# A diffusion step's first feed-forward with seven quarter products for eight, and its background modulation rows on TensorE

**Profiler page.** The page is one execution under the profiler, slowest core; times in us unless marked ns, Lnnn a source line. Parts: engine busy times, 40 slices in busy tenths (PEclk is TensorE's granted clock), DMA queues, the critical chain, the costliest instruction groups (busy, mean ns, idle before and its releaser), DMA issues.

```text
span 1566.4 us, 26496 instructions
## 1 busy us (share of the span) xinstructions
PE 1538.6 (98%) x10775; PEld 1483.5 (95%) x10775; DVE 1113.9 (71%) x1882; ACT 743.6 (47%) x1236; POOL 287.6 (18%) x344
## 2 busy tenths in 40 slices
PE   8989999999999999999999999999999999999998
PEld 6989788899999999999999899989999999999998
DVE  5657877866779746665467999988688468568453
ACT  3435555653544423442235766676365335335332
POOL 0010111000156524453253023221000000000000
PEclk9999999999999999999999999999999999999999
DMA  9332332132354544444333388875203222222322
GB/s 329 110 109 62 110 103 82 36 122 81 96 168 148 162 128 127 155 136 135 113 116 95 78 180 174 175 151 132 81 28 101 88 81 75 88 81 75 91 68 78
DMA packets 142464, 178.12 MB, mean 114 GB/s; under 512 B 13025, under 2 KB 121257, under 8 KB 141320
## 3 DMA queue, kind: packets, MB, share of 16 engines
q1 hardware_dynamic: 120128, 109.68, 22.3%
q0 software_dynamic: 21888, 66.66, 17.2%
q10 hardware_dynamic: 328, 0.10, 0.0%
HBM read 148.93 MB, written 2.79 MB: 97 GB/s over the span
## 4 chain that ended last, share of the span: by engine, by line
PE 87%; DVE 8%; ACT 2%; issue 1%; DMA 1%; POOL 0%; DVEq 0%; ACTq 0%
PE PS L777 23%; PE PS L779 22%; PE PS L782 22%; PE PS L858 5%; PE PS L860 5%; PE PS L859 5%; PE PS L1185 1%; PE PS L1196 1%; PE PS L1138 1%; DVE PTL L2698 1%; DMA MODA<-in_w_mod 1%; DVE WL L2099 0%; PE PS L1161 0%; DVE TMP L2288 0%; DVE X L2441 0%
## 5 line engine op out<-in xcount | busy, mean ns | idle before, releaser
L777 PE MATMUL PS<-HH,WH 128*128 128x320 f32 (+1 forms) x1168 | 269.6, 312 | 2.8 <-DVE HL L2299 2.2
L779 PE MATMUL PS<-HL,WH 128*128 128x320 f32 (+1 forms) x1168 | 266.1, 309 | 0.0
L782 PE MATMUL PS<-HH,WL 128*128 128x320 f32 (+1 forms) x1168 | 265.4, 308 | 0.0
L2425 DVE SCALAR_TENSOR_TENSOR X<-PS,MODV,X 128x128 f32<-128x128 f32 (+2 forms) x216 | 81.6, 434 | 185.4 <-PE PS L782 185.3
L777 PEld LDWEIGHTS PS<-HH,WH 128*128 128x128 f32 x1168 | 194.5, 188 | 7.5 <-issue 3.5
L779 PEld LDWEIGHTS PS<-HL,WH 128*128 128x128 f32 x1168 | 196.0, 188 | 0.0
L782 PEld LDWEIGHTS PS<-HH,WL 128*128 128x128 f32 x1168 | 195.8, 188 | 0.0
L2099 DVE TENSOR_TENSOR WL<-RAW,WH 128x2048 fp32r<-128x2048 f32 (+2 forms) x56 | 126.6, 2261 | 65.1 <-ACT WH L1503 64.9
L777 PE MATMUL PS<-HIDH,WH 128*128 128x320 f32 x704 | 163.0, 312 | 0.3 <-DVE HIDL L2356 0.3
L1867 ACT ACTIVATE BGW<-BGW,SC 128x512 f32<-128x512 f32 x112 | 80.8, 723 | 173.4 <-DVE BGACC L2247 124.0
L699 POOL TENSOR_TENSOR BGACC<-BGACC,BGW 128x512 f32<-128x512 f32 x97 | 132.4, 1365 | 159.8 <-ACT BGW L1867 158.6
(11 more groups left out here) (409 smaller groups left out, 3206.0 us busy)
## 6 DMA issues: line engine op xcount, KB each, us to landing
BGW<-in_w_mod POOLq DMA_DIRECT2D x112, 256.0 KB, 3.0
RAW<-in_ffn_w_gate SPq DMA_DIRECT2D x22, 1024.0 KB, 5.3
RAW<-in_ffn_w_up SPq DMA_DIRECT2D x22, 1024.0 KB, 5.4
MODA<-in_w_mod POOLq DMA_DIRECT2D x48, 256.0 KB, 3.7
RAW<-in_ffn_w_down SPq DMA_DIRECT2D x16, 768.0 KB, 4.7
RAW<-in_ffn_w_down SPq DMA_DIRECT2D x8, 1024.0 KB, 5.1
RAW<-in_conv_w_pw SPq DMA_DIRECT2D x16, 512.0 KB, 5.3
WL<-RAW POOLq DMA_DIRECT2D x8, 1024.0 KB, 9.8
```

The lines of the kernel that those rows point to most:

```text
L777: mm(o, wh, xh, start=first, stop=False)
L779: mm(o, wh, xl, start=False, stop=False)
L782: ins = mm(o, wl, xh, start=False, stop=last)
L2425: ins = V.scalar_tensor_tensor(out=X[:, m, t:t + b - a], in0=tile2(n)[:, bank, a:b], scalar=g, in1=X[:, m, t:t + b - a], op0=ALU.mult, op1 ...
```

**Timings so far.**

| | before |
|---|---|
| median of 3 runs | 1567.57 us (1566.51 to 1570.05) |
| profiled execution, span | 1566.4 us |
| TensorE busy | 1538.6 us (98%), 10775 matmuls |
| VectorE busy | 1113.9 us (71%) |
| ScalarE busy | 743.6 us (47%) |
| GpSimd busy | 287.6 us (18%) |
| share of the chain that ended last | TensorE 87%, VectorE 8% |
| block 0's feed-forward | about 425 to 860 us of the span |
| block 1's feed-forward | about 1121 us to the end |

**Computes.**

```python
def modulation(cond, w_mod, b_mod):
    m = jax.nn.silu(cond) @ w_mod + b_mod
    return jnp.split(m[..., None, :], 6, axis=-1)

def swiglu(h, w_gate, w_up, w_down):
    return (jax.nn.silu(h @ w_gate) * (h @ w_up)) @ w_down

for l in range(DEPTH):
    sh1_c, sc1_c, g1_c, sh2_c, sc2_c, g2_c = modulation(c_ctx, w_mod[l], b_mod[l])
    sh1_s, sc1_s, g1_s, sh2_s, sc2_s, g2_s = modulation(c, w_mod[l], b_mod[l])
    ...
    xp = xp + g1_c * op
    xs = xs + g1_s * os_
    hp = rms_norm(xp, norm_ffn[l]) * (1.0 + sc2_c) + sh2_c
    hs = rms_norm(xs, norm_ffn[l]) * (1.0 + sc2_s) + sh2_s
    xp = xp + g2_c * swiglu(hp, ffn_w_gate[l], ffn_w_up[l], ffn_w_down[l])
    xs = xs + g2_s * swiglu(hs, ffn_w_gate[l], ffn_w_up[l], ffn_w_down[l])
```

**Patch.**

- Block 0's gate and up take the seven quarter products as block 1's do, from the up product of tiles 2 and 3 on: 19 units (10 of up, 9 of gate). The weight blocks of block 0 from there on, down included, go through the ring of 512-column places that only block 1 used.
- Block 0's down product runs in chunks of 6, 6, 6 and 4 tiles instead of 8, 8 and 6.
- All 14 background half rows are formed by TensorE in the first 14 of the seven-product units that come after that first up unit: two groups of four row matmuls (fp32, 512 columns, 32 weight columns each) into the second bank of the unit's second tile, after the second and the fifth quarter product. VectorE transposes the result, TensorE sums and turns it in the following unit, after its first quarter product, and VectorE reads it. The partial rows on VectorE, ScalarE and GpSimd, with their closing sums, go.
- GpSimd only starts the transfers, into four places (six before).
- Ahead of the second block's output product of the convolution, 10 idle matmuls stand in place of the last closing sum and 2 idle ones.

```diff
-DOWN_K = ((8, 8, 6), (6, 6, 6, 4))
+DOWN_K = ((6, 6, 6, 4), (6, 6, 6, 4))
-FAST_FROM = (1, 2)
+FAST_FROM = 2
-BG_SLOTS = 6
+MOD_SLOTS = 4
+FAST_AT = tuple((kind, a) for a in range(4, FT, 2) for kind in ("gate", "up"))
+def bg_half(l, kind, a):
+    i = FAST_AT.index((kind, a)) if l == 0 and a > FAST_FROM else N_HALF
+    return i if i < N_HALF else None
+def bg_turn(l, kind, a):
+    i = FAST_AT.index((kind, a)) - 1 if l == 0 and a > FAST_FROM else -1
+    return i if 0 <= i < N_HALF else None
...
# GpSimd
+            filled(pool, ("rb", "ffn0"))
             for i in range(N_HALF * KT):
                 j, k = divmod(i, KT)
-                if i:
-                    pool.wait_ge(sem("bgw_used"), i)
-                if i + BG_SLOTS - 1 < N_HALF * KT:
-                    half_rows(i + BG_SLOTS - 1)
-                if k == 0 and j >= 2:
-                    filled(pool, ("mh", j - 2))
-                pool.wait_ge(sem("bgw_scaled"), i + 1)
-                acc, w = BGACC[j % 2][:, 1, :], BGW[i % BG_SLOTS][:]
...
+                if i >= MOD_SLOTS:
+                    pool.wait_ge(sem("modb_used"), (i - MOD_SLOTS) // GROUPS + 1)
+                l, c0 = divmod(FIRST_BG * D + j * 512, 6 * D)
+                pool.dma_start(MODB[i % MOD_SLOTS][:], w_mod[l, k * P:(k + 1) * P, c0:c0 + 512]).then_inc(modb_landed[i % MOD_SLOTS], 16)
...
# TensorE, fast_pair
                 quarter_product(one, b, h(HH, 0, 0), h(HL, 0, 0), True).then_inc(sem("fast_used"), 1)
+                if turn is not None:
+                    turn_half_rows(tile2(n2), turn)
                 two = begin(n1)
                 quarter_product(two[:, 0, 0:HALF], b + 1, h(HH, HALF_K, 0), h(HL, HALF_K, 0), True).then_inc(sem("fast_used"), 1)
+                if rows is not None:
+                    if turn is not None:
+                        pe.wait_ge(sem("half_read"), turn + 1)
+                    half_rows(tile2(n2), rows, 0)
                 copied(1)
...
                 quarter_product(one, b + 4, h(HH, 0, HALF), h(HL, 0, HALF), False).then_inc(sem("fast_used"), 1)
+                if rows is not None:
+                    half_rows(tile2(n2), rows, 1)
...
-            def half_sum(j, c):
...
-            def last_half_sum():
...
+            def half_rows(ps, j, step):
+                for g in range(GROUPS):
+                    k = GROUPS * step + g
+                    i = KT * j + k
+                    pe.wait_ge(modb_landed[i % MOD_SLOTS], 16 * (i // MOD_SLOTS + 1))
+                    ins = mm(ps[COLG * g:COLG * (g + 1), 1, :], SC[:, k, :], MODB[i % MOD_SLOTS][:], start=(step == 0), stop=(step == 1))
+                ins.then_inc(sem("modb_used"), 1)
+            def turn_half_rows(ps, j):
+                pe.wait_ge(sem("half_turned"), j + 1)
+                for g in range(GROUPS):
+                    ins = mm(ps[COLG * g:COLG * (g + 1), 1, 0:8], PICK[:], BGTURN[:, :, g, 0:2], start=True, stop=True)
+                ins.then_inc(sem("half_summed"), 1)
...
-            last_half_sum()
-            hold_clock(tile2(("mh", N_HALF - 1)), 2)
+            spare = begin(("pw2", 0))
+            hold_clock(spare, 10)
...
# VectorE
-            def half_steps(steps):
...
+            def turn_half(j, ps):
+                dve.wait_ge(sem("modb_used"), 2 * (j + 1))
                 if j:
-                    filled(dve, ("mh", j - 1))
...
+                    dve.wait_ge(sem("half_summed"), j)
+                V.transpose(BGTURN[:].rearrange("p i g c -> p (i g c)"), ps[:, 1, :]).then_inc(sem("half_turned"), 1)
+            def read_half(j, ps):
+                dve.wait_ge(sem("half_summed"), j + 1)
...
+                for s in range(2):
+                    ins = V.tensor_tensor(MODV[:, l, s, at:at + 4], src[:, :, s], b, ALU.add)
+                ins.then_inc(sem("half_read"), 1)
...
# VectorE, fast_posts
                 dve.wait_ge(sem("fast_used"), (FAST - 2) * q + 2)
                 dve.wait_ge(sem("fast_copied"), 4 * q + 1)
                 V.tensor_tensor(dst[0][:, left], ps1[:, 0, 0:HALF], dst[0][:, left], ALU.add).then_inc(sem("fast_added"), 1)
-                low_blocks(b + 4 + lead)
+                if turn is not None:
+                    read_half(turn, ps2)
+                low_blocks(u, b + 4 + lead)
...
                 V.tensor_tensor(dst[0][:, right], ps1[:, 1, 0:HALF], dst[0][:, right], ALU.add).then_inc(free_of(n1), 1)
+                if rows is not None:
+                    turn_half(rows, ps2)
```

More of the change, by code:

```diff
@@ L57 @@
 FIRST_SCALED = (0, 4)
-HID_SLOTS = (10, 8)
+HID_SLOTS = 8
+HID_ROOM = 10
 UNIT = 2048
@@ L196, in tile_order @@
     o += ["shift", ("cv", KT - 1)]
-    o += [("srow", "ln"), ("stat", "ln"), ("turn", "ln"), "mu", ("mh", N_HALF - 1), ("rb", "ln")] + [("pw2", m) for m in range(KT)] + ffn(1)
+    o += [("srow", "ln"), ("stat", "ln"), ("turn", "ln"), "mu", ("rb", "ln")] + [("pw2", m) for m in range(KT)] + ffn(1)
     o += [("y", KT - 1)]
@@ L351, in program @@
         quarter = HALF_K * HALF * 4
-        HFULL = [sb(f"HFULL{i}", [P, HALF_K, TOK], R_HID + (i * HID_SLOTS[0] + 2) * TOK * 4) for i in range(2)]
+        HFULL = [sb(f"HFULL{i}", [P, HALF_K, TOK], R_HID + (i * HID_ROOM + 2) * TOK * 4) for i in range(2)]
         T1H, T1L = [sb(n, [P, HALF_K, HALF], R_MOD + i * quarter, F32R) for i, n in enumerate(("T1H", "T1L"))]
@@ L390, in program @@
         REC8 = small("REC8", [P, QT])
+        BGTURN = small("BGTURN", [P, 4, GROUPS, COLG])
+        MODB = [sb(f"MODB{i}", [P, 512], R_ROOT + 2048 * i) for i in range(MOD_SLOTS - 1)] + [small("MODB3", [P, 512])]
         assert top[0] <= nc.sbuf_usable_end
@@ L413, in program @@
         moda_landed = [sem(f"moda_landed{i}") for i in range(ROW_SLOTS)]
-        bgw_landed = [sem(f"bgw_landed{i}") for i in range(BG_SLOTS)]
+        modb_landed = [sem(f"modb_landed{i}") for i in range(MOD_SLOTS)]
         def tile2(name):
@@ L530, in program, with ringed, layer, fast @@
         moved = [U[("glu", LOW_BY_DMA)] <= u < U[("glu", LOW_BY_DMA)] + KT for u in range(len(units))]
+        RING_AT = [U[("up", l, FAST_FROM)] for l in range(2)]
+        RING_END = [U[("glu", 0)], len(units)]
+        def ringed(u):
+            return any(a <= u < b for a, b in zip(RING_AT, RING_END))
+        def layer(u):
+            return 0 if u < RING_END[0] else 1
+        def fast(u):
+            return ringed(u) and units[u][0][0] in ("gate", "up")
+        BLK, FASTN, GATES, UPS, nblk = {}, {}, {}, {}, 0
+        for u in range(len(units)):
+            if not ringed(u):
+                continue
+            BLK[u] = nblk
+            nblk += FAST if fast(u) else units[u][1] // BLOCK
+            if fast(u):
+                FASTN[u] = len(FASTN)
+                GATES[u] = sum(units[v][0][0] == "gate" for v in FASTN if v < u)
+                UPS[u] = sum(units[v][0][0] == "up" for v in FASTN if v < u)
+        block_unit = [u for u in BLK for _ in range(FAST if fast(u) else units[u][1] // BLOCK)]
+        last_chunk = BLK[U[("down", 0, len(DOWN_K[0]) - 1, 0)]]
+        slot, place = [], 0
+        for b, u in enumerate(block_unit):
+            if b == BLK[RING_AT[layer(u)]]:
+                place = RING_AT[layer(u)] % 2 * RING // 2
+            if b == last_chunk:
+                place += RING_GAP
+            slot.append(place % RING)
+            place += 1
+        def before(b):
+            first = BLK[RING_AT[layer(block_unit[b])]]
+            return max((a for a in range(first, b) if slot[a] == slot[b]), default=None)
+        def unit_freed(eng, u):
+            if RING_END[0] <= u < RING_END[0] + 2:
+                block_used(eng, max(b for b in range(BLK[RING_AT[1]]) if slot[b] // (RING // 2) == u % 2))
+            elif u >= 2:
+                filled(eng, unit_last[u - 2])
+        def plain_before(u):
+            return sum(not ringed(v) for v in range(u + 1))
         def low_there(eng, u):
-            if u >= RING_AT:
-                eng.wait_ge(sem("block_low"), BLK[u + 1] if u + 1 in BLK else nblk)
+            if ringed(u):
+                eng.wait_ge(sem("block_low"), BLK[u] + (FAST if fast(u) else units[u][1] // BLOCK))
             elif moved[u]:
@@ L538, in low_there @@
             else:
[L539 to L553, removed]
+                eng.wait_ge(lo_done, plain_before(u) - sum(moved[:u]))
         def ring(w, b):
-            s = (b + RING_AT % 2 * RING // 2) % RING
-            return w[:].rearrange("p s (q n) -> p (s q) n", n=BLOCK)[:, s, :]
+            return w[:].rearrange("p s (q n) -> p (s q) n", n=BLOCK)[:, slot[b], :]
         def four(ap):
@@ L569, in block_source, with place_freed @@
             return (r[:, 0:HALF_K, 0:P], r[:, HALF_K:KT, 0:P], S2[:], S1[:], S3[:], S4[:], r[:, HALF_K:KT, P:2 * P])[i]
+        def place_freed(eng, b):
+            a = before(b)
+            if a is not None:
+                block_used(eng, a)
+            else:
+                first = RING_AT[layer(block_unit[b])]
```

(107 more changed lines are left out.)

255 lines of the change are left out of this document (77 added, 178 removed).

**Forecast.** The prediction took TensorE to bound the kernel: products -33, closing sums' waits -4, row groups +28, entry +4, read wait +12, transfers +4 sum to +11 us, so 1578 us, within 1562 to 1596.

**Outcome.** Run time went up by 2.5%.

The kernel after took 1607.39 us (median of 4 runs, 1606.22 to 1608.84), the kernel before 1567.34 us (median of 4, 1566.51 to 1570.05): the change made it slower by 40 us, ratio 1.0249, 95% interval 1.0236 to 1.0262.

What follows compares the result with a forecast made beforehand.

Steps and rivals of the forecast that it cites:

- Seven products for eight save 33 us: First block's feed-forward: 19 units drop from eight quarter products to seven, 228 matmuls of 320 columns fewer, 33 us saved.
- 28 groups of 1.0 us, 28 us: TensorE, 14 half rows: 28 groups of four row matmuls, each holding it 1.06 us with rows there, add 28 us.
- The transfers, 4 us, loosely: Four rows must land within three quarter products, 5.2 us; single transfers took 2.9 to 5.2 us; loosely 4 us added.
- TensorE waits for the read, 0.8 to 1 us, 13 times, 12 us: Units but the first: rows' first group waits for VectorE's add (0.49 us) and two reads (0.15 us each); 12 us added.
- The entry costs 4 us; the closing sums' waits go, 4 us: First seven-product unit of first block adds about 4 us; partial-row sums' wait, slower matmuls and last closing sum save 4.

Runs made afterwards that it cites:

- resident rows: Kernel after, but only the first four weight rows fetched and used for all groups (modulation values wrong): 1597.23 us, ratio to before 1.0182.
- the read apart: Kernel after, but the turned half goes into spare columns of the unit's first tile, so nothing on TensorE waits for its read: 1595.78 us, ratio to before 1.0174.

**Why the prediction was wrong.**

The forecast was 1578 us, 11 us slower; the kernel took 1607.4, 40 us slower. The side was right, the size and the range were not. Of the 29 us between them 4.7 lie in the wait for VectorE's read and 6.1 in the late transfers, two terms that were too small, 9.8 in slower products, a term left out, and 9.0 in other waits, which the forecast let cancel against the waits that went.

**Main cause of the outcome.** The background rows' place on TensorE. With every row left out and the rest of the change kept, the kernel took 1540.5 us against 1607.4 with them, so the rows cost 67 us on the engine that bounds the kernel, where the rest of the change, the seven products for eight above all, saves 28. In the kernel before, VectorE, ScalarE and GpSimd formed these rows beside TensorE, which was busy 358 of 358 us meanwhile. Of the 67 us about 36 are the row products themselves, with their turns and what they slow beside them: with their inputs resident and nothing waiting for the read the kernel took 1576.8 us, 36.3 more than without rows and still 0.6% slower than before. The other 31 us are the two waits that they brought.

**"Seven products for eight save 33 us": right.** In the first block's feed-forward the products took 436.3 us before and 402.6 us in the kernel without rows, 33.7 less.

**"28 groups of 1.0 us, 28 us": right where the rows are there.** With resident rows the groups held TensorE for 28.0 and 29.0 us. The forecast's own row, 1.06 us a group, would have made 29.7; that is the time from a group's first start to its last end, and the next product starts at 1.00 us.

**"The transfers, 4 us, loosely": mis-sized.** The groups held TensorE for 38.1 us; with resident rows it was 29.0 and the kernel 10.2 us faster. The forecast had both numbers in hand, 5.2 us between two groups and 2.9 to 5.2 us for one transfer, but compared the first with a single transfer. GpSimd issues the four one after the other, 0.53 us apart, once the group before has freed the places, so the last row landed 5.3 to 6.8 us after the first issue. In the trace of the kernel after 12 of the 14 second groups took more than 1.0 us, up to 2.8. A weight unit of 1 MB moved at the same time at some of them; the transfer engines were then busy to 0.98 at 330 GB/s.

**"TensorE waits for the read, 0.8 to 1 us, 13 times, 12 us": the mechanism right, its size wrong.** It took 16.7 us, waits of 0.72, 1.58 and 2.67 us. The forecast counted the add (0.49 us) and the two reads (0.15 us each) as if VectorE were free when the second quarter product ended. It was not: in the unit with a wait of 2.67 us it had four steps of 0.6 us at sums and low parts of weights to finish first. The wait itself comes from where the turned half lies, in the first 8 of the 512 columns that the next row products write. With the turned half in spare columns of the other tile it was not needed, and the kernel took 1595.8 us.

**Left out: what waits and groups do to the products around them.** The products took 412.4 us in the kernel after and 402.6 without rows: 9.8 us that no term held. Most of it stands right beside the groups, the turning products and the waits: the product ahead of each and the one behind it take some 0.1 us more than the 0.147 of the others (the first one behind a group 0.25 us). Summed over the trace that is 10.7 us in the kernel after and 2.2 without rows. The clock is little of it: its slow stretches cost 2.8 us in the kernel after (near 562 and 872 us), but 2.2 in the kernel without rows too (804 to 809 us), at the end of the stage. With resident rows and the read apart the products were 5.4 us slower than without rows (408.0), with no slow stretch at all.

**"The entry costs 4 us; the closing sums' waits go, 4 us": the wait of 2.0 us went, the rest did not balance, as there is an end too.** The entry's wait was 1.6 us. The last closing sum, priced at 1 us, gave nothing back: behind the first block's feed-forward the kernels before and after take 697.4 and 697.5 us. At the last seven-product unit and behind it TensorE waited three times 1.1 us for ScalarE's copies and 3.5 us for the hidden activations' low part, and 1.4 us at the next norm's sums; the waits other than for the read rose from 3.0 to 12.0 us. But for 1.7 us ahead of row products, gone with resident rows, they stand in the kernel without rows as well. With the three skipped places of the ring used the 1.1 us and the 3.5 us went, and 8.2 us appeared at the convolution's first product: 1610.9 us.

**The sum, again.** Forecast -33 - 4 + 28 + 4 + 12 + 4 = +11. Measured in the trace: products -33.7, groups +28.0, late transfers +10.1, read +16.7, slower products +9.8, other waits +9.0, small products +0.2: +40.1. Four terms, each one too small or absent, all on the same side. The read was priced as if VectorE were free, the transfers as if the four were issued at once.

**How the two waits hide each other is argued, not shown.** With the read's wait taken away alone the rows took 44.6 us instead of 38.1. The places are freed by the first group, so the second group's transfers have the same three products' time in both kernels; what differs is when the weight unit's transfer falls. With the read apart one was issued 0.4 us before the rows and they landed in 5.8 to 6.2 us; in the kernel after the same one was issued 3.2 us before them and they landed in 2.9 to 4.0 us, and the group that used them took 1.0 us instead of 3.0. Over all rows the median was 4.0 us instead of 3.6. No run moved the weight transfers by themselves.

**Not tried.** No run kept the rows on VectorE, ScalarE and GpSimd beside the seven products. The 1540.5 us without rows are a mark for such a kernel, not a forecast of it: VectorE, which the seven products also need, was busy for 276 of the stage's 415 us without any row.

**What to carry to other kernels.**

Work that other engines do beside a full one can be nearly free, as it was here (TensorE busy 358 of 358 us); moving it to the full one must be paid by what it frees there, and here it freed one wait of 2.0 us for 67 us of cost. Price a product put onto the bounding engine with everything that it must wait for, and ask what the engine that has to answer is doing at that moment in its own order, not how busy it is on average. Price a set of transfers from the release of its places to the landing of its last one. And take two suspected waits away together as well as one by one: here 11.6 and 10.2 us became 30.6.

**What the runs showed of the hardware.**

- Four fp32 row products of 512 columns with 32 weight columns each, side by side in the four column groups, hold TensorE for 1.00 us together, as long as 6.8 of the 320-column products at 0.147 us. The Trainium skill, page "TensorE: Matmul & The Clock Gate", section "Measured speedup vs the span model", gives a measured speedup of 2.38 for three column tiles packed side by side (M = 32, N = 512); no run here ran the four one by one.
- The clock halved behind a wait of 2.67 us at 560 us (0.50 for 3.1 us) and behind the one of 3.52 us at 871 us (0.56 over the next 3.5 us), but not behind an equal wait of 2.67 us at 706 us, and not behind one of 3.52 us in the kernel with resident rows and the read apart (837 us, products every 0.147 us).
- Four transfers of 256 KB that GpSimd issued in a row left 0.53 us apart; the first landed after 2.8 to 4.3 us, the last 5.3 to 6.8 us after the first issue (kernel after).
